# A hybrid decoder layer on eight cores: who makes the gate's parts, the carried sum and the copies of turned keys

**Trace summary.** How to read it: one execution, slowest core, us unless ns; L and a number is a source line. 1 busy time by engine, 2 the same in 40 slices (tenths; PEclk the granted TensorE clock), 3 DMA queues, 4 the chain that set the end, 5 groups by cost and what they waited for, 6 DMA issues and landing times.

```text
span 1170.4 us, 23705 instructions; the slowest of 8 cores (1158.8 to 1170.4 us)
## 1 busy us (share of the span) xinstructions
PE 1081.2 (92%) x7080; PEld 562.9 (48%) x7080; DVE 673.6 (58%) x1312; ACT 572.5 (49%) x1331; POOL 145.0 (12%) x188
## 2 busy tenths in 40 slices
PE   4776979899869999999999899899999999999997
PEld 2332434444546666655555455444444444444443
DVE  5985337776745666666666667544433333347765
ACT  4875447766635565656666456543321222133422
POOL 0000015445520000000000000300011111000011
PEclk9988999999989999999999999999999999999999
DMA  8665328611156222355325997990247545029533
GB/s 193 190 149 123 83 57 161 133 51 43 42 86 96 51 56 55 60 87 96 65 60 96 126 133 125 122 155 1 45 90 99 79 50 68 1 53 233 130 127 127
DMA packets 198527, 111.05 MB, mean 95 GB/s; under 512 B 164609, under 2 KB 185473, under 8 KB 198402
## 3 DMA queue, kind: packets, MB, share of 16 engines
q1 hardware_dynamic: 148930, 67.02, 27.6%
q0 software_dynamic: 49472, 42.51, 23.0%
HBM read 90.36 MB, written 16.84 MB: 92 GB/s over the span
## 4 chain that ended last, share of the span: by engine, by line
PE 66%; ACT 9%; DVE 9%; issue 7%; DMA 7%; SPq 1%; DVEq 1%; ACTq 1%; POOL 0%; POOLq 0%
PE bank L559 16%; PE bank L965 9%; PE bank L925 7%; PE bank L1001 5%; PE bank L982 5%; PE bank L960 5%; DMA kqT<-kqn 4%; PE bank L793 4%; PE bank L770 2%; PE bank L958 2%; PE bank L574 2%; ACT PT L1090 2%; DVE ssq L1384 1%; PE bank L734 1%; PE bank L991 1%
## 5 line engine op out<-in xcount | busy, mean ns | idle before, releaser
L559 PE MATMUL bank<-wbuf,hTo 128*128 128x512 bf16 x1152 | 268.2, 383 | 2.0 <-DVE kqn L1398 2.0
L559 PEld LDWEIGHTS bank<-wbuf,hTo 128*128 128x128 bf16 x1152 | 129.4, 119 | 101.8 <-issue 5.2
L965 PE MATMUL bank<-hTo,wfc 128*128 128x512 bf16 x512 | 120.9, 379 | 0.0
L1090 ACT ACTIVATE PT<-bank 128x512 bf16<-128x512 f32 x192 | 104.5, 600 | 25.9 <-PE bank L594 25.4
L1265 ACT ACTIVATE sg<-bank 128x512 f32<-128x512 f32 x64 | 38.3, 598 | 151.9 <-PE bank L965 151.9
L1384 DVE TENSOR_REDUCE ssq<-sqs 128x8 f32<-128x512 f32 x117 | 79.7, 681 | 22.3 <-ACT sqs L1079 20.5
L1037 ACT ACTIVATE rs<-ssq 128x8 f32<-128x8 f32 x117 | 24.6, 210 | 134.4 <-DVE ssq L1384 134.0
L925 PE MATMUL bank<-hTo,wbuf 128*128 128x512 bf16 x384 | 84.8, 383 | 0.2 <-issue 0.2
L559 PE MATMUL bank<-wbuf,hTh 128*128 128x512 bf16 x336 | 83.0, 391 | 0.3 <-DVE kqn L1398 0.3
L1397 DVE TENSOR_TENSOR tr<-bank,rs 128x128 f32<-128x128 f32 x117 | 34.1, 292 | 78.6 <-ACT rs L1039 78.6
L965 PEld LDWEIGHTS bank<-hTo,wfc 128*128 128x128 bf16 x512 | 50.1, 98 | 60.4
(11 more groups left out here) (223 smaller groups left out, 1944.4 us busy)
## 6 DMA issues: line engine op xcount, KB each, us to landing
wbuf<-w_in POOLq DMA_DIRECT2D x24, 512.0 KB, 6.4
xt<-xs SPq DMA_DIRECT2D x18, 512.0 KB, 5.4
xr<-xs SPq DMA_DIRECT2D x16, 512.0 KB, 3.9
out<-of POOLq DMA_DIRECT2D x16, 512.0 KB, 2.9
scr<-ost SPq DMA_DIRECT2D x32, 130.0 KB, 1.9
nat<-scr SPq DMA_DIRECT2D x32, 130.0 KB, 3.7
ubst<-xs SPq DMA_DIRECT2D x8, 512.0 KB, 5.2
scru<-ubb POOLq DMA_DIRECT2D x16, 256.0 KB, 2.4
```

The lines of the kernel that those rows point to most:

```text
L559: mm = pe.matmul(m.banks[tile % 4], lhsT=m.hsrc(b.L0, 128, b.d, c), rhs=W[:, c, :], start=(c == 0), stop=(c == 7))
L965: mm = pe.matmul(B[2 * p + 1], lhsT=wt[:, goff + c, :], rhs=m.hTo[:, c, tok], start=(c == 0), stop=(c == 7))
L1090: act.activation(out=m.PT[e % 4], in_=m.banks[4 + which], func=AF.Exp, scale=0.125).then_inc(s["ex"], 1)
```

**Starting point.**

| what | us |
|---|---|
| time, median of 3 runs | 1181.38 |
| the profiled execution, its own time | 1171.98 |
| its span on the slowest core | 1170.4 |
| spans of the eight cores | 1158.8 to 1170.4 |
| TensorE busy, of the span | 1081.2 (92%) |
| VectorE busy | 673.6 (58%) |
| ScalarE busy | 572.5 (49%) |
| GpSimd busy | 145.0 (12%) |

**Task.**

```python
logit = (glr @ w_g2 + b_g)                       # glr = h @ W_glr, rank 16
lg = log_sigmoid(logit) / 16                     # (B, S, 4 heads, 128)
cum = cumsum(lg)                                 # within a chunk
att = einsum(q * exp(cum), k * exp(-cum))        # causal within the chunk
new_state = exp(last) * state + einsum(k * exp(last - cum), v)
o = att @ v + (q * exp(cum)) @ state
```

**Change tried.** GpSimd takes over `gate_parts` for sets 1 to 4 and the carried sum `nr`; ScalarE makes a second, f32 copy of half of the gate rows for it. `glr` has two buffers. VectorE copies the turned keys of the odd units, ScalarE those of the even ones. In TensorE's order the gate rows stand before the key projection and the logits of their unit, and in ScalarE's before the unit's `gate`. The issues of two weight loads on GpSimd follow the carried sums.

```diff
@@ -110,6 +110,11 @@
 X_STEPS = [[0, 1, 2, 3], [4, 5], [6, 7]] + [[t] for t in range(8, 20)] + [[], []] + [[t] for t in range(20, 32)] + [[] for _ in range(10)]
+def gate_copies(g):
+    return g + 1 + min(g, 4)
 def x_slot(t):
@@ -246,7 +251,7 @@
         self.top = base
         self.ef = self.ring("ef", 2, [128, 512], F32)
         self.ek = self.ring("ek", 2, [128, 512], F32)
-        self.glr = self.alloc("glr", [128, 512], BF16)
+        self.glr = self.ring("glr", 2, [128, 512], BF16)
         self.w2s = self.alloc("w2s", [128, 512], BF16)
         self.ktk4 = self.ring("ktk", 2, [128, 4, 4, 128], BF16)
         self.Wgl = self.alloc("Wgl", [128, 8, 16], BF16)
...
@@ -717,7 +722,7 @@
             pe.wait_ge(s["ef"], u)
         if u >= 21:
             pe.wait_ge(s["qtT"], u - 16)
-        pe.matmul(m.banks[0], lhsT=m.w2s[:, h * 128:(h + 1) * 128], rhs=m.glr, start=True, stop=True).then_inc(
+        pe.matmul(m.banks[0], lhsT=m.w2s[:, h * 128:(h + 1) * 128], rhs=m.glr[u // 4 % 2], start=True, stop=True).then_inc(
             s["lgt_ps"], 1)
     def k_proj(u):
@@ -753,7 +758,7 @@
         tv = m.bankb[(2, 5)[u % 2]][:, 0:512].rearrange("p (i t) -> p i t", t=128)
         pe.wait_ge(s["ktT"], u + 1)
         if u >= 2:
-            pe.wait_ge(s["ktk"], u - 1)
+            pe.wait_ge(s[("ktk", "ktd")[u % 2]], u // 2)
         src = m.ktT[unit_tile(u)]
         for i in range(4):
             t = pe.transpose(out=tv[:, i, :], in_=src[:, i * 128:(i + 1) * 128], identity=m.ident)
@@ -761,7 +766,8 @@
     def halo_rows(c):
         if c == 0:
-            pe.wait_ge(s["ktk"], 16)
+            pe.wait_ge(s["ktk"], 8)
+            pe.wait_ge(s["ktd"], 8)
             pe.wait_ge(s["hT"], 16)
         if c >= 2:
             pe.wait_ge(s["gt"], c - 1)
@@ -855,13 +861,13 @@
     pe.wait_ge(s["w2s_in"], 96)
     logits(0)
     for u in range(16):
+        if u % 4 == 2:
+            if u >= 6:
+                pe.wait_ge(s["glr"], gate_copies(u // 4))
+            gate_rows(u // 4 + 1, m.banks[4])
         if u >= 1:
             k_proj(u)
         logits(u + 1)
-        if u % 4 == 2:
-            if u >= 6:
-                pe.wait_ge(s["glrd"], u // 4 + 1)
-            gate_rows(u // 4 + 1, m.banks[4])
         if u >= 1:
             k_transposes(u - 1)
         for t in X_STEPS[1 + u]:
@@ -1116,8 +1122,12 @@
     def gate_rows(g, bank):
         act.wait_ge(s["glr_ps"], g + 1)
-        act.wait_ge(s["lgt_ps"], 4 * g)
-        act.activation(out=m.glr, in_=bank, func=AF.Copy).then_inc(s["glr"], 1)
+        if g >= 2:
+            act.wait_ge(s["lgt_ps"], 4 * g - 4)
+        act.activation(out=m.glr[g % 2], in_=bank, func=AF.Copy).then_inc(s["glr"], 1)
+        if 1 <= g < 5:
+            act.wait_ge(s["glrc"], g)
+            act.activation(out=m.glrest[64:128, :], in_=bank[64:128, :], func=AF.Copy).then_inc(s["glr"], 1)
     def gate(u):
@@ -1201,10 +1211,10 @@
     stats(5)
     for u in range(16):
         decays(u)
-        gate(u + 1)
         if u % 4 == 2:
             gate_rows(u // 4 + 1, m.banks[4])
-        if u >= 1:
+        gate(u + 1)
+        if u >= 1 and u % 2 == 1:
             key_rows(u - 1)
         for t in X_STEPS[2 + u]:
             stats(t)
@@ -1213,8 +1223,6 @@
         if x >= 1:
             gate(u)
         decays(u)
-        if x == 0:
-            key_rows(15)
         halo_rows(2 * x)
         halo_rows(2 * x + 1)
         if x == 3:
...
@@ -1494,15 +1502,16 @@
     def gate_parts(g, bank):
         rest = m.glrest
-        v.wait_ge(s["glr"], g + 1)
-        v.tensor_tensor(out=rest[64:128, :], in0=bank[64:128, :], in1=m.glr[64:128, :], op=ALU.subtract).then_inc(
+        v.wait_ge(s["glr"], gate_copies(g))
+        if g == 5:
+            v.wait_ge(s["glrc"], 5)
+        v.tensor_tensor(out=rest[64:128, :], in0=bank[64:128, :], in1=m.glr[g % 2][64:128, :], op=ALU.subtract).then_inc(
             s["glrd"], 1)
         v.wait_ge(s["glrd"], g + 1)
-        v.tensor_copy(out=m.glr[64:128, :], in_=rest[64:128, :]).then_inc(s["glrb"], 1)
+        v.tensor_copy(out=m.glr[g % 2][64:128, :], in_=rest[64:128, :]).then_inc(s["glrb"], 1)
         v.wait_ge(s["glrb"], g + 1)
-        v.tensor_tensor(out=m.glr[96:128, :], in0=rest[96:128, :], in1=m.glr[96:128, :], op=ALU.subtract).then_inc(
+        v.tensor_tensor(out=m.glr[g % 2][96:128, :], in0=rest[96:128, :], in1=m.glr[g % 2][96:128, :], op=ALU.subtract).then_inc(
             s["glrc"], 1)
     def normalise(t):
@@ -1516,15 +1525,10 @@
     def sums(u):
-        ef, h = m.ef[u % 2], u % 4
+        ef = m.ef[u % 2]
         v.wait_ge(s["sp"], u + 1)
         if u < 16:
             v.tensor_tensor_scan(out=ef, data0=ef, data1=ef, initial=0.0, op0=ALU.add, op1=ALU.max).then_inc(s["cum"], 1)
-            v.wait_ge(s["cum"], u + 1)
-            if u >= 4:
-                v.wait_ge(s["nr"], u - 3)
-            v.scalar_tensor_tensor(out=m.nr[u // 4 + 1][:, h:h + 1], in0=ef[:, 511:512], scalar=-1.0 / 16,
-                                   in1=m.nr[u // 4][:, h:h + 1], op0=ALU.mult, op1=ALU.add).then_inc(s["nr"], 1)
         else:
             v.tensor_tensor_scan(out=ef, data0=m.rmask, data1=ef, initial=0.0, op0=ALU.mult, op1=ALU.add).then_inc(s["cum"], 1)
@@ -1552,6 +1556,11 @@
         v.scalar_tensor_tensor(out=m.qtT[unit_tile(u)], in0=bank.rearrange("p (i t) -> p i t", t=128), scalar=128.0 ** -0.5,
                                in1=m.ef[u % 2].rearrange("p (i t) -> p i t", t=128), op0=ALU.mult, op1=ALU.mult).then_inc(
             s["qtT"], 1)
+    def key_rows(u):
+        tv = m.bankb[5][:, 0:512].rearrange("p (i t) -> p i t", t=128)
+        v.wait_ge(s["kt_ps"], u + 1)
+        v.tensor_copy(out=m.kd4[u // 4][:, :, (u % 4) * 128:(u % 4 + 1) * 128], in_=tv).then_inc(s["ktd"], 1)
     def band(j):
         v.wait_ge(s["att_ps"], j + 1)
...
@@ -1609,8 +1618,8 @@
     for u in range(16):
         keys(u)
         sums(u + 1)
-        if u % 4 == 2:
-            gate_parts(u // 4 + 1, m.banks[4])
+        if u >= 2 and u % 2 == 0:
+            key_rows(u - 1)
         for t in X_STEPS[1 + u]:
             if t < 16:
                 rows(t)
@@ -1621,9 +1630,8 @@
         if x >= 1:
             sums(u)
         if x == 0:
-            keys(u)
-        if x >= 1:
-            keys(u)
+            key_rows(15)
+        keys(u)
         queries(u)
         if x == 3:
             gate_parts(5, m.banks[2])
@@ -1756,12 +1764,32 @@
     pool.wait_ge(s["x_in1"], 16)
     pool.dma_start(out=m.Wkg[:, 0], in_=m.wkg_d[:, 0]).then_inc(s["wk_in0"], 16)
     pool.dma_start(out=m.Wkg[:, 1:4], in_=m.wkg_d[:, 1:4]).then_inc(s["wk_in1"], 16)
-    for k in range(2):
-        pool.wait_ge(s["k_ps"], 2 * k + 1)
-        pool.dma_start(out=m.Wqg[:, 4 * k:4 * k + 4, :], in_=m.wqg_d[:, 4 * k:4 * k + 4, :]).then_inc(s["wq_in"], 16)
-    for k in range(4):
-        pool.wait_ge(s["k_ps"], 2 * k + 5)
-        pool.dma_start(out=m.Wvg[:, 2 * k:2 * k + 2, :], in_=m.wvg_d[:, 2 * k:2 * k + 2, :]).then_inc(s["wv_in"], 16)
+    def rest_of_halo(u):
+        h = u % 4
+        pool.wait_ge(s["cum"], u + 1)
+        if u == 0:
+            pool.wait_ge(s["g_zero"], 2)
+        if u >= 1:
+            pool.wait_ge(s["nr"], u)
+        if u % 4 == 3:
+            pool.wait_ge(s["glrc"], u // 4 + 2)
+        pool.tensor_scalar(out=m.nr[u // 4 + 1][:, h:h + 1], in0=m.ef[u % 2][:, 511:512], scalar1=-1.0 / 16,
+                           scalar2=m.nr[u // 4][:, h:h + 1], op0=ALU.mult, op1=ALU.add).then_inc(s["nr"], 1)
+    def gate_parts(g):
+        rest = m.glrest
+        pool.wait_ge(s["glr"], gate_copies(g))
+        pool.wait_ge(s["glrc"], g)
+        pool.wait_ge(s["nr"], 4 * g - 1)
+        pool.tensor_tensor(out=rest[64:128, :], in0=rest[64:128, :], in1=m.glr[g % 2][64:128, :], op=ALU.subtract).then_inc(
+            s["glrd"], 1)
+        pool.wait_ge(s["glrd"], g + 1)
+        pool.tensor_copy(out=m.glr[g % 2][64:128, :], in_=rest[64:128, :]).then_inc(s["glrb"], 1)
+        pool.wait_ge(s["glrb"], g + 1)
+        pool.tensor_tensor(out=m.glr[g % 2][96:128, :], in0=rest[96:128, :], in1=m.glr[g % 2][96:128, :], op=ALU.subtract).then_inc(
+            s["glrc"], 1)
     def out_store(j):
         pool.wait_ge(s["ubb"], 4 * j + 4)
         pool.dma_start(out=m.scru[j * 128:(j + 1) * 128, :], in_=m.ubb[j % 2]).then_inc(s["u_st%d" % (j % 2)], 16)
@@ -1775,6 +1803,16 @@
             pool.tensor_scalar(out=m.Sb[j % 2][:, h * 256:(h + 1) * 256], in0=m.U[:, h, :], scalar1=m.dec[:, h, j:j + 1],
                                scalar2=None, op0=ALU.mult).then_inc(s["Sb"], 1)
+    for u in range(16):
+        rest_of_halo(u)
+        if u % 4 == 2:
+            gate_parts(u // 4 + 1)
+        if u % 2 == 0 and u < 4:
+            k = u // 2
+            pool.dma_start(out=m.Wqg[:, 4 * k:4 * k + 4, :], in_=m.wqg_d[:, 4 * k:4 * k + 4, :]).then_inc(s["wq_in"], 16)
+        if u % 2 == 0 and 4 <= u < 12:
+            k = u // 2 - 2
```

(11 more changed lines are left out.)

**Outcome.** Change in run time: +1.2%.

The changed kernel takes 1193.05 us (median of 4 runs, 1192.23 to 1197.64) where the kernel before takes 1181.33 us on the same chip: 1.0116 times as long, with a 95% interval of 1.0094 to 1.0137. It is slower by 11.7 us. The experiments ran on two other chips, each beside the kernel before; on the second of them the changed kernel was run once more, and the ratio was 1.0085 [1.0045, 1.0124].

What follows compares the result with a forecast made beforehand. ScalarE and VectorE were taken to set the halo units' period, about 4.1 us. 3 sets x 2 + 3 - 3 = 6 us, about 2 hidden by the DMA wait, leaves about 4 us slower: 1185 us, between 1174 and 1194.

Steps and rivals of the forecast that it cites:

- the new order delays the logits, and the step across a gate set becomes 9.9 us: Halo units, set at 57 us: gate rows and key projection first, logits near 61.8, decay about 67.6, 4.9 us late.
- 6.2 us for GpSimd's three operations: Gate parts at that set: three GpSimd operations of 512 run from about 61.1 to 67.3, the next carried sum behind them.
- 2.7 us from the logits to the carried sum: Same halo set: after logits near 61.8, exponential, logarithm and scan bring the sum to about 64.5.
- I expect 3 us of that back over the next three units: Units after the late decay: no longer waiting for VectorE's parts, they regain 3 of 4.9 us, leaving 2 us lost a set.
- A steady unit of 3.9 us in place of 4.1, worth 3 us: Sixteen halo units: ScalarE and VectorE relieved of work, so the steady unit shortens, some 3 us gained in all.
- the DMA wait hides about 2 us: Last gate set, which waited until 98.93 for turned tiles from the DMA: that wait hides about 2 us of earlier delay.
- What comes behind that wait: Behind the last set's DMA wait: GpSimd's 6 us are exposed, about 3 us later than VectorE's parts.
- everything behind is serial: After the halo units: nothing is made up, so about 4 us of delay reach the end.

**Why the prediction had the direction right and the size wrong.**

The forecast was 3.7 us slower (1185 us, 1174 to 1194); measured were 11.7 us slower, 1193.05 us. The range held it, near its upper end, and the size was off by a factor of three. The forecast was a sum of terms: 2 us lost at each of three gate sets (a decay 4.9 us late, of which 3 us come back), 3 us more behind the fifth set's rows, 3 us gained in the steady units, and 2 us hidden by a wait for a DMA.

**The main cause.** In the sixteen halo units one loop sets the pace: logits, exponential, logarithm, scan, carried sum, decay, keys; in every fourth unit gate rows and their parts join it. The change lengthens that loop at each of the four sets: the step from decay to decay across the gate rows went from 5.2 to 10.1 us (third set, mean of the cores). It does so in two ways, which the runs separate: the unit's own logits stand behind the gate rows, and GpSimd makes the parts for the next block's logits too late. The table has the ratio to the kernel before on the same chip and, in brackets, how much later than in the kernel before the products over the halo keys begin; all four have GpSimd's carried sum, VectorE's key copies and the two buffers.

| | parts on VectorE | parts on GpSimd |
|---|---|---|
| gate rows behind projection and logits | 0.9943 [0.9902, 0.9983] (2.4 us earlier) | 1.0059 [1.0036, 1.0083] (7.3 us) |
| gate rows ahead of them | 1.0172 [1.0145, 1.0198] (19.3 us) | 1.0116 [1.0094, 1.0137] (14.0 us), the change; once more on another chip 1.0085 (13.4 us) |

With the old order, moving the parts to GpSimd costs 9.7 us at the halo products; given that, the new order costs a further 6.7 us. The two do not simply add: the new order with the parts on VectorE costs 21.7 us, and from there GpSimd's parts win 5.3 back, since they do not stand behind the late scan. With both put back, the rest of the change brings the halo products 2.4 us forward, 0.2% of the time. Each harm is seen in the traces: the logits of the unit come 5.1 us after the start of the gate rows instead of ahead of them, and the logits of the next block come 8.6 us after that start in place of 5.7 (slowest core; 4.9 and 9.0 in the mean of the cores).

**That the new order delays the logits, and the step across a gate set becomes 9.9 us: right in sum by luck, wrong in its terms.** The forecast had 57.66 to 67.6; measured 62.36 to 72.35, 10.0 us, on the slowest core, and 10.1 in the mean. But it took 6.2 us for GpSimd's three operations, from the 1.03 us of one with 256 elements per partition; measured were 3.2 us where nothing disturbed them (1.16, 0.61, 1.16 with the gaps, 67.41 to 70.61) and 4.1 to 4.2 in 23 of 32 cases. In place of the missing time stand two things that the forecast had not. TensorE, which waits 1.7 to 3.3 us for turned tiles just ahead of the gate rows, mostly runs them at half clock, 3.46 us for 1.89; the kernel before shows the same at its fifth set, 3.57 us behind a wait of 3.62. Kept busy with twelve extra matmuls, TensorE ran them in 1.89 us, and the halo products began 5 us earlier. And VectorE's scan and GpSimd's third part hold each other up by about 1 us: on the slowest core the scan took 2.20 us for 1.23, on most the part 2.1 for 1.16. The forecast also allowed 2.7 us from the logits to the carried sum; in the kernel before they are 3.9 (57.34 to 61.19).

**"I expect 3 us of that back over the next three units": this is the step that failed.** After the late decay the three following steps took 14.2 us (72.35 to 86.50) where they took 15.0 before (62.75 to 77.7): 0.8 us came back, not 3. In the mean of the eight cores the step across the gate rows was 4.3, 4.9 and 4.2 us longer in the second, third and fourth set, and of that -0.3, 1.2 and 0.6 came back. The kernel before loses time there at two points, the late logits of the next block and a key projection at half clock (3.23 us at 66.46). Only the first eased. The projection is still at half clock, again behind a pause (2.57 us, one burst of 1.0 us, then the projection):

```profile
74.85 3.62 PE L739 MATMUL bank<-hTh,wbuf 128*128 128x512 bf16 x8
...
79.05 0.69 ACT L1143 ACTIVATE ef<-bank,negb 128x512 f32<-128x512 f32 x1 [1.70 <-PE bank L725]
```

so ScalarE idles 1.70 us for the logits, in a unit that had been relieved of its key copy. With TensorE kept busy ahead of the gate rows, 2.2 us came back in the third set (mean of the cores). At the fifth set's rows the terms of the forecast make 1 us (three sets of 2, less 3 for the steady units and 2 for the DMA wait); measured are 11.0 us, 3.7 us a set with nothing taken off.

**A steady unit of 3.9 us in place of 4.1, worth 3 us: not there in the changed kernel.** At full clock, units with ScalarE's key copy took 4.1 to 4.3 us. Those without took 3.9 us at full clock (core 0), but on the slowest core 5.8 with a projection at half clock, which hides the relief. It shows only where the order and the parts are put back, as 2.4 us at the halo products.

**That the DMA wait hides about 2 us: it hid nothing.** The gate rows of the fifth set still wait for the DMA, on the slowest core for longer than before:

```profile
111.76 3.57 PE L706 MATMUL bank<-hTo,Wglr 128*128 128x512 bf16 x8 [7.96 <-DMA hTo<-qtT]
```

The transposes that it waits for are issued behind the same late units, so all of the delay went through it: in the mean of the cores the last of them began 11.1 us later than before, the gate rows 11.0. **What comes behind that wait was right in size:** 3 us forecast; measured 16.0 us from those rows to the halo products in place of 13.0. With the old order and the parts on GpSimd it is 15.0, with the old order and the parts on VectorE 12.6, so GpSimd's parts cost 2.4 there and the order 1.0. That GpSimd would need 6 us for them was wrong there too.

**That everything behind is serial: right.** The span less the beginning of the halo products is 1053.9 us before and 1056.4 after (1055.9 in the second trace of the changed kernel). None of the delay was made up; what the 2.0 to 2.5 us on top of it are stays open.

What the terms make in place of the forecast: 11.0 us up to the fifth set, 3.0 behind it, 14.0 at the halo products, on the mean of the cores; 11.7 in the measured time. The traces do not explain that difference; the profiled execution of the kernel before took 1171.98 us, 9 us less than its median, so 11.7 is probably too small. The first theory of the experiments, that the order was nearly all of it, fell too: with it put back alone, 0.6% remained. So did the one that the carried sum's place in GpSimd's queue was the rest: made on VectorE, with the old order, it left the ratio at 1.0062.

**What to carry to other kernels.**

Work handed to an idle engine is judged by when its result is needed, not by what the busy engine is spared: here the parts took 2.0 us on VectorE and 3.2 to 4.2 us on GpSimd with an extra copy ahead of them, inside a loop that nothing else shortened, and the step that waits for them only grew. An operation that has to wait for data should stand behind the work that is ready, or the in-order engine holds that up as well; and here the wait also put the engine at half clock. Two edits in one loop need their four combinations measured: each of these two looked different according to whether the other was in. A relief that is spread evenly over units is lost in those units that wait for something else: look at each of the steps of a period, not at their mean.

**What the runs showed of the hardware.**

VectorE and GpSimd slow each other. The scan on VectorE, which reads two operands from SBUF, takes 1.23 us alone and 2.20 us beside GpSimd's third part; with the old order that part runs beside VectorE's normalisation, and it takes 1.95 us in place of 1.16. The one that begins second is stretched. In the changed kernel the scan began first in 23 of 32 cases, by about 0.1 us: it took 1.23 us each time, and the third part 2.1. Where the part began first, it took 1.16 and the scan grew by nearly the time for which both ran (0.31, 0.97 and 1.12 us of overlap gave scans of 1.39, 2.05 and 2.20 us). The Trainium skill, "GPSIMD Engine Reference", section 1, says that GpSimd's interfaces to SBUF are shared with VectorE, with contention for VectorE instructions that have two SBUF inputs. The traces agree, with 0.8 to 1.0 us where the two ran together for most of their time.

GpSimd's subtraction over 512 elements a partition took 1.16 us where VectorE's took 0.69, the cast 0.61 where it took 0.42. The Trainium skill, "GPSIMD Engine Reference", section 4.1, puts elementwise work of two inputs at about twice VectorE's time; the trace has 1.7 times for the subtraction with no contention.

TensorE's granted clock fell to its lower level, 1.2 of 2.4 GHz (631 ns a matmul in place of 379), in 19 of the 24 gate sets two to four of the changed kernel, after waits of 1.7 to 3.3 us behind short bursts, and in none of the 24 where extra matmuls filled these waits. In the other five it stayed at 2.4 GHz behind waits of 1.7 to 2.8 us, so the length of the last wait alone does not decide it. The Trainium skill, "TensorE: Matmul & The Clock Gate", section "HAM oscillation — how this bites in real kernels", describes a matmul kernel whose waits for data between bursts put TensorE back to half clock each time. The traces agree in kind, with a mean granted clock of 0.77 to 0.79 in these sets on the slowest core, but not each time, as said.
